# Turning five more residual quarters and the p inputs without TensorE in a two-block transformer kernel

## The chip, the cores and the metric

One Trainium2 chip; the kernel runs on one of its cores. The metric is the device time in microseconds (us) of one execution, as the median of several runs.

## What is computed

Two transformer blocks in fp32 on 256 tokens of width 2048, one after the other. Cut to the projections and the residual stream, which the change touches:

```python
# first block
u = rms_norm(h, ln_mix_pre)                    # "in1": u @ w_in, seven parts of 1024 columns
mixed = concat([o_rec, o_att]) @ w_out         # "out1" (o_rec: HGRN2 recurrence, o_att: dilated attention)
h = h + rms_norm(mixed, ln_mix_post)
y = conv_gated_mlp(rms_norm(h, ln_ffn_pre))    # "up", then "down1", "down1b"
h = h + rms_norm(y, ln_ffn_post)
h = h + (p @ w_pe) * sigmoid(h @ w_pg)         # "pe1"/"pe2" and "pg1"
# second block
z = rms_norm(h, attn_norm_g) @ w_in_2          # "in2", five parts of 1024 columns
h = h + concat([o_diff, o_gmlp]) @ w_out_2     # "out2"
f = rms_norm(h, ffn_norm_g)
h = h + (silu(f @ ffn_w1) * (f @ ffn_w3)) @ ffn_w2   # "glu", then "down2", "down2b"
h = h + (p_2 @ pl_w_up) * sigmoid(h @ pl_w_gate)     # "pg2"
return rms_norm(h, final_norm_g)
```

p and p_2 are 256x256. The products are fp32 accurate: each factor is split into a high and a low fp32r part, and TensorE sums high x high, high x low and low x high.

## The kernel before

**Streams and chunks.** All weights pass through the core once, as 428 chunks of 1 MB (512 rows by 512 columns) in 14 phases (`PHASES`). SyncE (SP) loads a chunk into one of four `raw` buffers (line 350). ScalarE (ACT) rounds it to `w_hi` (`high`, line 781); it may do so for chunk c when TensorE is done with chunk c-2, as there are two `w_hi` buffers. VectorE (DVE) makes `w_lo` = raw - w_hi (`low`, line 1861). TensorE (PE) multiplies the chunk with 24 matmuls of 512 columns (`by_rows`, lines 1422 to 1424). At the program's position j each of ScalarE and VectorE first does `high` or `low` for chunk j+2, and then what its `at` table has for j. All queues are in order: what is written before a `high` or `low` delays it.

**Groups.** A step i of a phase has two groups gr of 512 output columns, each in its own PSUM banks. In the phases of 8 chunks a step, chunks 0 to 3 belong to group 0 and 4 to 7 to group 1, and the chunk number q within a group says which quarter of the left factor (512 of its 2048 rows) it needs. "out2" alone takes the groups by turns: chunk j is group j % 2 and quarter j // 2. `group_free` makes TensorE wait at the first chunk of a group until the banks have been read. In the first step of a projection of the residual, TensorE waits ahead of each quarter for `factor_ready`.

**Turning.** A residual quarter h (two tiles of 128 tokens by 512) must be transposed before it can be a left factor. Two ways exist. On TensorE: `turn` (line 1388), eight 128x128 transposes into PSUM, then `turned_high` on ScalarE (lines 832, 848) and `turned_low` on VectorE (line 1970). Or in blocks: `turn_h` (VectorE turns 32x32 blocks, two instructions, line 1946), `put_h_blocks` (SP stores them to DRAM, line 535), `take_h_blocks` (SP reads them back in another order with four DMAs, line 543), `staged_high` (ScalarE, line 844 or 841) and `staged_low` (VectorE, line 1961 or 1956). Before, "in2" and "glu" take their quarters 0 and 1 in blocks and 2 and 3 on TensorE; "pg2" takes 0 to 2 in blocks and 3 on TensorE. p and p_2 are turned on TensorE by `transpose_p` (line 1408, four transposes each), during "out1" and "down1".

**Other steps touched.** In "in1", `merge(l)` (VectorE, line 2268) puts the scores of one level of the recurrence in place; `level(l+1)` on TensorE (line 1660) waits for it. Ahead of "up", ScalarE sums the squares of the residual's quarters (`row_squares`, line 821), and `token_roots` (line 801) takes the roots. `silu_gate` (line 1137) and `sigmoid` (line 1202) read group banks on ScalarE. `put_h` (line 517) stores the residual to DRAM once the squares are done. `map_evacuation` and `turn_maps` take the query and key groups of "in2" out of PSUM.

Of the kernel before, what the change touches and what calls it, by code (L numbers as in the profile page):

```python
# [30 lines left out]
BEFORE_MAPS = IN1_TURNS + UP_TURNS + 2  # L31
BEFORE_UNITS = BEFORE_MAPS + 4
BEFORE_GLU = IN1_TURNS + UP_TURNS + 10
# [7 lines left out]
TURNED = {"in1": 0, "up": 4, "pg1": 8, "in2": 10, "glu": 12, "pg2": 13}  # L41
H_BLOCKS = {"in2": 2, "glu": 2, "pg2": 3}
H_BLOCKS_BEFORE = {"in2": 0, "glu": 8, "pg2": 21}
# [23 lines left out]
def bucket_runs():  # L67
# [10 lines left out]
    return [(int(bucket[a]), a, b) for a, b in zip(edges, edges[1:])]  # L78

# [23 lines left out]
def two_blocks_program(nc: bass.Bass, t: dict, out: bass.AP):  # L103
    plan = stream_plan()
    ctx = ExitStack()
    with ctx:
# [42 lines left out]
        up_turned_dram = nc.dram_tensor("up_turned_rows", (P, 1024), F32, kind="Internal").ap()  # L149
        h_dram = nc.dram_tensor("h_rows", (3, P, 1024), F32, kind="Internal").ap()  # L150
# [65 lines left out]
        h_turned = {"in2": xw(4096, 1024), "glu": gw(14336, 1024), "pg2": xw(6144, 1024)}  # L216
        h_staged = {"in2": [xw(5120, 1024)] * 2, "glu": [gw(15360, 1024), gw(16384, 1024)], "pg2": [xw(7168, 1024)] * 3}
# [56 lines left out]
        p_in = ff_out[0][:, 0:2, :].rearrange("p a d -> p (a d)")  # L274
# [62 lines left out]
        def _(sp):  # L337
# [14 lines left out]
            def columns(ph, mats, width, kts=KT, at=None, order=None, peel=0, column=None, after=None, by_tiles=False):  # L352
                def body(i):
                    for j in range(plan[ph]["body"]):
# [4 lines left out]
                        gr, q = (j % 2, j // 2) if by_tiles else divmod(j, kts // 4)  # L359
# [97 lines left out]
            def load_p(src):  # L457
                sp.dma_start(p_in.rearrange("p (a d) -> p a d", a=2), src).then_inc(sem("p_landed"), 16)

            def load_second_p(i):  # L460
                sp.wait_ge(sem("up_product"), plan["up"]["iters"])
                load_p(t["p_2"][0, 0].rearrange("(a p) d -> p a d", p=P))
# [67 lines left out]
            def put_h_blocks(ph, q):  # L530

                n = h_block_no(ph, q)
                sp.wait_ge(sem("blocks_turned"), n + 1)
                sp.wait_ge(sem("blocks_loaded"), 64 * n)
                sp.dma_start(up_turned_dram, h_turned[ph]).then_inc(sem("blocks_stored"), 16)

            def take_h_blocks(ph, q):

                sp.wait_ge(sem("blocks_stored"), 16 * (h_block_no(ph, q) + 1))
                if q and ph != "glu":  # L540
                    sp.wait_ge(sem("factor_ready"), FACTOR[ph] + q)
                for j in range(4):
                    sp.dma_start(block_rows(h_staged[ph][q], j), block_column(up_turned_dram, j)).then_inc(sem("blocks_loaded"), 16)

            def at_step(n, f):

                return lambda i: f() if i == n else None

            sp.wait_ge(sem("att_out"), 1)
            load_p(t["p"][0, 0].rearrange("(a p) d -> p a d", p=P))  # L550
            load_row("out1", t["ln_mix_post"])
            columns("out1", [(t["w_out"][0], 0), (t["w_out"][0], 512)], 1024, order=OUT_ORDER)
# [10 lines left out]
                        9: take_h, 11: load_second_p, 13: load_down_row, 14: take_first})  # L563
# [19 lines left out]
            def put_ws(i):  # L583

                if i == 1:
                    sp.wait_ge(sem("ws_turned"), 1)
                    sp.dma_start(up_turned_dram, ws_turned).then_inc(sem("bias_stored"), 16)
# [8 lines left out]
            def put_maps(half):  # L596

                def put(i):
                    if i in (1, 2):
                        n = 2 * (i - 1) + half  # L600
# [5 lines left out]
            def take_maps(half):  # L606

                def take(i):
                    if i in (1, 2):
                        n = 2 * (i - 1) + half  # L610
# [6 lines left out]
                    at={1: put_maps(0), 2: both(take_maps(0), put_ws), 3: take_ws, 5: put_maps(1), 6: take_maps(1)},  # L617
# [14 lines left out]
            columns("out2", [(t["w_out_2"][0], 0), (t["w_out_2"][0], 512)], 1024, peel=2, by_tiles=True,  # L632
# [6 lines left out]
                    at={6: earlier(put_blocks), 7: earlier(take_blocks)})  # L639
# [8 lines left out]
            columns("pg2", [(t["pl_w_gate_2"][0], 0), (t["pl_w_gate_2"][0], 512)], 1024, at={6: load_final_row}, peel=2)  # L648
# [2041 lines left out]
```

## Time and profile before

| | us |
|---|---|
| median of 3 runs (2427.99 to 2428.62) | 2428.26 |
| the profiled execution, its own time | 2428.62 |
| its span in the profile | 2426.5 |
| TensorE busy | 2412.1 (99%) |
| VectorE busy | 1378.0 (57%) |
| ScalarE busy | 1169.1 (48%) |
| GpSimd (POOL) busy | 123.9 (5%) |
| granted TensorE clock | 0.999 |

The span is the profiled stretch; the 2.1 us between it and the execution's own time lie around the program. Busy time of TensorE is modelled (matmuls overlap), so small waits hide in it; they are read from the starts of neighbouring matmuls in the timeline.

### The profile page before, as it was taken

The numbers are of one execution on the slowest core, as the hardware profiler recorded it, in microseconds if no ns is written. First come the engines' busy times: TensorE is split into PE (matmuls) and PEld (weight loads), VectorE is DVE, ScalarE is ACT, GpSimd is POOL, SyncE is SP. The second block draws the span as 40 slices with busy tenths as digits, with TensorE's granted clock in tenths as the row PEclk, the third lists the DMA queues.
The fourth block names the chain that finished last, engine by engine and source line by source line (L and its number), as shares of the span: only waits on it lengthen the run. The fifth ranks groups of instructions, "written<-read, shape, count | busy, mean of one in ns | idle before, by whom it ended". The sixth has DMA issues, their size and how long they took to land.

```text
span 2426.5 us, 27768 instructions
## 1 busy us (share of the span) xinstructions
PE 2412.1 (99%) x11020; PEld 2007.8 (83%) x11020; DVE 1378.0 (57%) x1153; ACT 1169.1 (48%) x1105; POOL 123.9 (5%) x138
## 2 busy tenths in 40 slices
PE   9999999999999999999999999999999999999998
PEld 8888888888888888888888888888888888888886
DVE  6877645656666666444665474654545445444445
ACT  5554554656656565333454464453343433433344
POOL 5000000001111011000000000000010100100000
PEclk9999999999999999999999999999999999999999
DMA  7566555587777778765677755766766767666653
GB/s 258 184 206 198 168 178 188 192 287 238 234 244 252 236 235 255 258 206 196 216 242 252 243 174 173 231 202 209 227 213 214 227 207 224 232 225 214 213 208 122
DMA packets 270353, 526.77 MB, mean 217 GB/s; under 512 B 11914, under 2 KB 42048, under 8 KB 269376
## 3 DMA queue, kind: packets, MB, share of 16 engines
q1 hardware_dynamic: 269824, 524.82, 66.1%
q8 instruction: 60, 0.98, 0.2%
q10 hardware_dynamic: 448, 0.79, 0.1%
q14 instruction: 21, 0.17, 0.0%
HBM read 490.95 MB, written 35.39 MB: 217 GB/s over the span
## 4 chain that ended last, share of the span: by engine, by line
PE 98%; ACT 1%; DVE 0%; issue 0%; DMA 0%; DVEq 0%; SPq 0%; ACTq 0%
PE ps L1422 31%; PE ps L1424 31%; PE ps L1423 31%; PE ps L1415 2%; PE ps L1416 1%; PE ps L1388 1%; PE ps L1660 1%; ACT w_hi L781 0%; PE ps L1675 0%; DVE w_lo L1861 0%; DMA h<-in_x_dram 0%; PE ps L1802 0%; PE ps L1644 0%; PE ps L1681 0%; ACT g_work L821 0%
## 5 line engine op out<-in xcount | busy, mean ns | idle before, releaser
L1861 DVE TENSOR_TENSOR w_lo<-raw,w_hi 128x2048 fp32r<-128x2048 f32 x424 | 980.4, 2312 | 1003.5 <-ACT w_hi L781 1003.3
L781 ACT ACTIVATE w_hi<-raw 128x2048 fp32r<-128x2048 f32 x424 | 812.8, 1917 | 1214.8 <-PE ps L1424 1175.7
L1422 PE MATMUL ps<-w_hi,xa 128*128 128x512 f32 x1856 | 724.4, 390 | 0.5 <-DVE w_lo L1861 0.5
L1424 PE MATMUL ps<-w_hi,xa 128*128 128x512 f32 x1856 | 722.6, 389 | 0.0
L1423 PE MATMUL ps<-w_lo,xa 128*128 128x512 f32 x1856 | 722.5, 389 | 0.0
L1422 PE MATMUL ps<-w_hi,g 128*128 128x512 f32 x1408 | 550.0, 391 | 0.0
L1424 PE MATMUL ps<-w_hi,g 128*128 128x512 f32 x1408 | 548.2, 389 | 0.0
L1423 PE MATMUL ps<-w_lo,g 128*128 128x512 f32 x1408 | 548.0, 389 | 0.0
L1422 PEld LDWEIGHTS ps<-w_hi,xa 128*128 128x128 f32 x1856 | 348.6, 188 | 73.1 <-issue 0.9
L1424 PEld LDWEIGHTS ps<-w_hi,xa 128*128 128x128 f32 x1856 | 348.5, 188 | 72.8
L1423 PEld LDWEIGHTS ps<-w_lo,xa 128*128 128x128 f32 x1856 | 348.6, 188 | 71.2
L1422 PEld LDWEIGHTS ps<-w_hi,g 128*128 128x128 f32 x1408 | 264.4, 188 | 55.5 <-issue 0.9
L1424 PEld LDWEIGHTS ps<-w_hi,g 128*128 128x128 f32 x1408 | 264.4, 188 | 54.8
L1423 PEld LDWEIGHTS ps<-w_lo,g 128*128 128x128 f32 x1408 | 264.5, 188 | 54.3
L1415 PE MATMUL ps<-xa,w_hi 128*128 128x512 f32 x256 | 90.1, 397 | 1.3 <-DVE w_lo L2057 0.7
L754 POOL TENSOR_TENSOR g<-ff,g 128x512 f32 x22 | 37.6, 1728 | 804.9 <-ACT g L1143 804.9
L2420 DVE SCALAR_TENSOR_TENSOR ff<-ff,cols 128x255 f32<-128x255 f32 (+1 forms) x176 | 73.1, 478 | 0.0
L1416 PE MATMUL ps<-xa,w_lo 128*128 128x256 f32 x256 | 71.2, 278 | 0.0
L745 POOL TENSOR_TENSOR ff<-ff 128x1024 f32<-128x1024 f32 x11 | 26.4, 2404 | 742.0 <-DVE ff L2420 742.0
L1415 PEld LDWEIGHTS ps<-xa,w_hi 128*128 128x128 f32 x256 | 48.1, 188 | 13.1 <-issue 1.7
L1416 PEld LDWEIGHTS ps<-xa,w_lo 128*128 128x128 f32 x256 | 48.2, 188 | 0.0
L1122 ACT ACTIVATE ff<-ff,cols 128x256 f32<-128x256 f32 x88 | 45.6, 588 | 1.7 <-ACT ff L1111 1.6
(312 smaller groups left out, 994.5 us busy)
## 6 DMA issues: line engine op xcount, KB each, us to landing
raw<-in_ffn_w_dram SPq DMA_DIRECT2D x132, 1024.0 KB, 5.1
raw<-in_w_in_dram SPq DMA_DIRECT2D x94, 1024.0 KB, 5.2
raw<-in_w_up_dram SPq DMA_DIRECT2D x88, 1024.0 KB, 5.7
raw<-in_w_down_dram SPq DMA_DIRECT2D x44, 1024.0 KB, 5.1
raw<-in_w_out_dram SPq DMA_DIRECT2D x32, 1024.0 KB, 5.1
raw<-in_w_pg_dram SPq DMA_DIRECT2D x16, 1024.0 KB, 6.0
raw<-in_pl_w_gate_dram SPq DMA_DIRECT2D x16, 1024.0 KB, 5.1
up_turned_rows<-h SPq DMA_DIRECT2D x22, 512.0 KB, 3.0
```

The source lines that it names most:

```text
L745: pool.tensor_tensor(ff_sum[1][:, :, :], ff_out[0][:, :, :], ff_out[1][:, :, :], ALU.mult)\
L754: last = pool.tensor_tensor(in_blocks(g[:, bass.ds(i * 4, 4), S + a * P:S + (a + 1) * P]), staged_half(staged, a), in_blocks(g[:, bass.ds( ...
L781: A(w_hi[j % SPLIT][:, :], raw[s][:, :], ACT.Copy).then_inc(sem("w_hi_ready"), 1)
L1122: A(ff_out[gr][:, n, :], ff_sum[gr][:, n, :], ACT.Identity, bias=cols[:, bass.ds(c + col["conv_b"], 1)], scale=cols[:, bass.ds(c + col["co ...
L1388: last = nc.tensor.transpose(bank(turn_bank(q), 2)[:, k * S + a * P:k * S + (a + 1) * P], h_rows[:, a, (4 * q + k) * P:(4 * q + k + 1) * P ...
L1415: mm(ps[:, 4 * gr + n, :], hi[:, k, w], x, start=begin, stop=False)
L1416: return mm(ps[:, 4 * gr + n, 0:S], lo[:, k, w], x[:, 0:S], start=False, stop=end)
L1422: mm(o, high, hi, start=begin, stop=False)
L1423: mm(o, high, lo, start=False, stop=False)
L1424: return mm(o, low, hi, start=False, stop=end)
L1861: V.tensor_tensor(w_lo[j % SPLIT][:, :], raw[j % RAW][:, :], w_hi[j % SPLIT][:, :].bitcast(F32), ALU.subtract).then_inc(sem("w_lo_ready"), 1)
L2420: V.scalar_tensor_tensor(ff_out[gr][:, n, tap:S], ff_sum[gr][:, n, 0:S - tap], cols[:, bass.ds(c, 1)], ff_out[gr][:, n, tap:S], ALU.mult, ...
```

## The change

It moves eight pieces of TensorE work to VectorE, ScalarE and DMA or changes when helpers run:

- Quarters 2 and 3 of "in2" and "glu" and quarter 3 of "pg2" are turned in blocks. The five `turn` calls go, with `turned_high` and `turned_low`; `turn_h`, `put_h_blocks`, `take_h_blocks`, `staged_high`, `staged_low` come.
- The first step of "in2", "glu" and "pg2" takes its column groups by turns (`in_turn`), on all queues. The evacuation of their group 0 moves from chunk 3 to chunk 6.
- p and p_2 are turned in blocks (`turn_p`, `put_p`, `take_p`); `embed` and `embed_parts` read the staged copy.
- `merge(1)` and `merge(2)` run ahead of `low` at their positions (a `before` table) and not after it.
- The last of the three late `row_squares("up")` and `token_roots("up")` run behind `high` for chunk 3 of "up" and not ahead of it.

```diff
+def in_turn(ph, i):
+    return ph == "out2" or ph in ("in2", "glu", "pg2") and isinstance(i, int) and i == 0
...
+            def put_p(n):
+                sp.wait_ge(sem("p_turned"), n)
+                sp.dma_start(p_dram, p_turned[n - 1]).then_inc(sem("p_landed"), 16)
+            def take_p(n):
+                sp.wait_ge(sem("p_landed"), 96 * n - 64)
+                for j in range(4):
+                    column = bass.AP(p_dram.tensor, p_dram.offset + P * j, [[512, 32], [32 * 512, 4], [1, P]])
+                    sp.dma_start(block_rows(p_in[n - 1], j), column).then_inc(sem("p_landed"), 16)
...
             columns("in2", ..., peel=5,
-                    at={1: put_maps(0), 2: both(take_maps(0), put_ws), 3: take_ws, 5: put_maps(1), 6: take_maps(1)},
+                    at={1: put_maps(2), 2: both(take_maps(2), put_ws),
+                        3: both(at_step(0, lambda: put_h_blocks("in2", 2)), take_ws),
+                        4: both(at_step(0, lambda: take_h_blocks("in2", 2)), put_maps(0)),
+                        5: both(take_maps(0), put_maps(3)),
+                        6: lambda i: (at_step(0, lambda: put_h_blocks("in2", 3))(i), put_maps(1)(i), take_maps(3)(i)),
+                        7: both(at_step(0, lambda: take_h_blocks("in2", 3)), take_maps(1))},
...
             columns("glu", ..., peel=2,
-                    at={6: earlier(put_blocks), 7: earlier(take_blocks)})
+                    at={4: at_step(0, lambda: put_h_blocks("glu", 2)), 5: at_step(0, lambda: take_h_blocks("glu", 2)),
+                        6: lambda i: put_h_blocks("glu", 3) if isinstance(i, int) and i == 0 else put_blocks(i),
+                        7: lambda i: take_h_blocks("glu", 3) if isinstance(i, int) and i == 0 else take_blocks(i)})
...
-            columns("pg2", ..., at={6: load_final_row}, peel=2)
+            columns("pg2", ..., peel=2,
+                    at={5: at_step(0, lambda: put_h_blocks("pg2", 3)),
+                        6: both(at_step(0, lambda: take_h_blocks("pg2", 3)), load_final_row)})
...  ScalarE
-            for q in range(1, 4):
-                row_squares("up", q)
+            row_squares("up", 1)
+            row_squares("up", 2)
+            def last_squares():
+                row_squares("up", 3)
+                token_roots("up")
...
-                0: lambda: (turned_high("in2", 3), row_squares("in2", 3)),
+                0: lambda: (staged_high("in2", 2), row_squares("in2", 3)),
                 1: lambda: token_roots("in2"),
-                3: lambda: map_evacuation(0),
+                3: lambda: staged_high("in2", 3),
+                6: lambda: map_evacuation(0),
...
-            stream("glu", {0: first(lambda: (turned_high("glu", 3), row_squares("glu", 3))),
-                           1: first(lambda: token_roots("glu")), 2: earlier_glu, 3: silu_gate}, peel=1)
+            stream("glu", {0: first(lambda: row_squares("glu", 3)),
+                           1: first(lambda: (token_roots("glu"), staged_high("glu", 2))), 2: earlier_glu,
+                           3: lambda i: staged_high("glu", 3) if isinstance(i, int) and i == 0 else silu_gate(i),
+                           6: first(lambda: silu_gate(0))}, peel=1)
...  TensorE
-                        gr, q = (j % 2, j // 2) if ph == "out2" else divmod(j, per)
+                        gr, q = (j % 2, j // 2) if in_turn(ph, i) else divmod(j, per)
...
-                   inside={(0, 2): lambda: turn("glu", 2), (1, 0): lambda: turn("glu", 3)})
-            stream("pg2", ..., unroll=True, inside={(1, 2): lambda: turn("pg2", 3)})
+            stream("pg2", ..., unroll=True)
...  VectorE
-            stream("in1", evac_first, unroll=True, at=positions({
+            stream("in1", evac_first, unroll=True, before=positions({23: lambda: merge(1), 26: lambda: merge(2)}), at=positions({
...
-                0: lambda: (turned_low("in2", 3), row_sums("in2")),
+                0: lambda: (turn_h("in2", 3), staged_low("in2", 2), row_sums("in2")),
                 1: lambda: norm_scale("in2"),
+                3: lambda: staged_low("in2", 3),
...
-                   at={0: first(lambda: (turned_low("glu", 3), row_sums("glu"))), 1: first(lambda: norm_scale("glu"))})
+                   at={0: first(lambda: row_sums("glu")), 1: first(lambda: (norm_scale("glu"), staged_low("glu", 2))),
+                       3: first(lambda: staged_low("glu", 3))})
```

## Rows read from the trace of the kernel before

**Rows 1.** The page: busy time by engine (part 1), the chain by engine (part 4).

```profile
PE 2412.1 (99%) x11020; PEld 2007.8 (83%) x11020; DVE 1378.0 (57%) x1153; ACT 1169.1 (48%) x1105; POOL 123.9 (5%) x138
...
PE 98%; ACT 1%; DVE 0%; issue 0%; DMA 0%; DVEq 0%; SPq 0%; ACTq 0%
```

**Rows 2.** Waits of TensorE for merge: who for whom, us in total, times, longest.

```profile
PE ps L1660 <- DVE g_work L2268: 0.6, 2, 0.3
```

**Rows 3.** The chain of work in order of time: start us, us, what.

```profile
383.14 0.44 PE ps L1408 x4
...
1274.13 0.87 PE ps L1388 x8
...
2337.26 0.87 PE ps L1388 x8
```

**Rows 4.** Groups by line, TensorE's transposes: count, busy us, mean ns, idle before.

```profile
L1388 PE MATMUL ps<-ident,h 128*128 128x128 f32 x116 | 16.2, 272 | 0.0
```

**Rows 5.** Timeline of TensorE in "in1" and "up": start us, us, what, idle before.

```profile
159.79 0.39 PE L1424 MATMUL ps<-w_hi,xa 128*128 128x512 f32 x1
160.49 2.02 PE L1660 MATMUL ps<-g_work 128*128 128x128 f32 x16 [0.31 <-DVE g_work L2268]
...
199.91 0.39 PE L1424 MATMUL ps<-w_hi,xa 128*128 128x512 f32 x1
200.13 1.95 PE L1660 MATMUL ps<-g_work 128*128 128x128 f32 x16
...
479.61 0.39 PE L1424 MATMUL ps<-w_hi,xa 128*128 128x512 f32 x1
480.45 0.47 PE L1422 MATMUL ps<-w_hi,xa 128*128 128x512 f32 x1 [0.46 <-DVE w_lo L1861]
```

**Rows 6.** Timeline of ScalarE at the starts of "up", "in2" and "glu".

```profile
476.08 1.90 ACT L781 ACTIVATE w_hi<-raw 128x2048 fp32r<-128x2048 f32 x1
...
1250.07 1.70 ACT L844 ACTIVATE g<-xa_work,cols 128x256 fp32r<-128x256 f32 x4
...
1291.44 1.92 ACT L781 ACTIVATE w_hi<-raw 128x2048 fp32r<-128x2048 f32 x1 [2.67 <-PE ps L1424]
...
1603.88 1.92 ACT L781 ACTIVATE w_hi<-raw 128x2048 fp32r<-128x2048 f32 x1 [3.52 <-PE ps L1424]
1609.32 1.92 ACT L781 ACTIVATE w_hi<-raw 128x2048 fp32r<-128x2048 f32 x1 [3.52 <-PE ps L1424]
...
1624.21 1.28 ACT L801 ACT_TABLE_LOAD   x1
1625.51 0.30 ACT L801 ACTIVATE tok<-tok,eps 128x2 f32<-128x2 f32 x1
...
1636.11 1.27 ACT L1137 ACTIVATE ff<-ps,tok 128x512 f32<-128x512 f32 x2
```

**Rows 7.** Timeline of VectorE: merge in "in1"; block turn, staged low and low around "in2".

```profile
159.00 1.35 DVE L2268 COPY_PREDICATED g_work<-g_work,ps 128x512 f32<-128x512 uint32 x2
...
1251.18 1.30 DVE L1946 STREAM_TRANSPOSE xa_work<-h 128x512 f32<-128x512 f32 x2
...
1256.62 2.19 DVE L1961 SCALAR_TENSOR_TENSOR g<-xa_work,cols,g 128x128 fp32r<-128x128 f32 x8
...
1293.78 2.29 DVE L1861 TENSOR_TENSOR w_lo<-raw,w_hi 128x2048 fp32r<-128x2048 f32 x1
```

**Rows 8.** Timeline of SP's queue: two stores of turned blocks in "out2".

```profile
1565.84 0.34 SPq L535 DMA_DIRECT2D up_turned_rows<-g_work  x1
...
1574.90 0.34 SPq L535 DMA_DIRECT2D up_turned_rows<-g_work  x1
```

**Rows 9.** SP's waits in total: the second store waited for the first's blocks.

```profile
SPq L534 <- DMA g_work<-up_turned_rows: 3.7, 1, 3.7
```

**Rows 10.** Line 543, the four DMAs that take the blocks back, all 28.

```profile
DMA to landing us min/median/max: 2.6/4.1/7.0
```

**Rows 11.** DMA issues of 484 to 485 us in "up": KB each, us to landing.

```profile
raw<-in_w_up_dram SPq DMA_DIRECT2D x1, 1024.0 KB, 11.2
```

More of the change, by code:

```diff
@@ L40 @@
 GAIN_ROW_NO = {"out1": 1, "down1": 2, "out": 3}
-TURNED = {"in1": 0, "up": 4, "pg1": 8, "in2": 10, "glu": 12, "pg2": 13}
-H_BLOCKS = {"in2": 2, "glu": 2, "pg2": 3}
-H_BLOCKS_BEFORE = {"in2": 0, "glu": 8, "pg2": 21}
+TURNED = {"in1": 0, "up": 4, "pg1": 8}
+H_BLOCKS_BEFORE = {"in2": 0, "glu": 10, "pg2": 25}
 SPREAD = {"in1": 1}
@@ L1058, in embed @@
             def embed(n):
-                act.wait_ge(sem("p_transposed"), n)
-                A(p_x[:, :, 0:S], tiles(bank(7)), ACT.Copy).then_inc(sem("p_high"), 1)
+                act.wait_ge(sem("p_landed"), 96 * n)
+                for a in range(2):
+                    last = A(in_blocks(p_x[:, :, a * P:(a + 1) * P]), staged_half(p_in[n - 1], a), ACT.Copy)
+                last.then_inc(sem("p_high"), 1)
             def embed_group(ph, n):
@@ L1131, in silu_gate @@
             def silu_gate(i):
-                act.wait_ge(sem("chunks_multiplied"), done("glu", i, 3))
+                act.wait_ge(sem("chunks_multiplied"), done("glu", i, 6 if in_turn("glu", i) else 3))
                 act.wait_ge(sem("glu_scale_ready"), 1)
@@ L1198, in sigmoid @@
             def sigmoid(ph, n):
-                act.wait_ge(sem("chunks_multiplied"), done(ph, n // 2, 4 * (n % 2) + 3))
+                act.wait_ge(sem("chunks_multiplied"), done(ph, n // 2, 6 + n if in_turn(ph, n // 2) else 4 * (n % 2) + 3))
                 if n >= 2:
@@ L1207, in _ @@
                 4: lambda i: (row_squares("in2", 2 * i), steps({1: lambda: staged_high("in2", 1)})(i)),
-                5: steps({1: lambda: turned_high("in2", 2)}),
                 7: steps({0: lambda: sigmoid("pg1", 1)})})
@@ L1213, in map_evacuation @@
             def map_evacuation(n):
-                act.wait_ge(sem("chunks_multiplied"), done("in2", n // 2, 4 * (n % 2) + 3))
+                act.wait_ge(sem("chunks_multiplied"), done("in2", n // 2, 6 + n if n < 2 else 4 * (n % 2) + 3))
                 act.wait_ge(sem("in2_scale_ready"), 1)
@@ L1400, in spread_scale @@
                 last.then_inc(sem("scale_spread"), 1)
-            def transpose_p(ph, n):
-                pe.wait_ge(sem("p_landed"), 16 * n)
-                pe.wait_ge(sem("banks_read"), plan[ph]["group"])
-                for k in range(2):
-                    for a in range(2):
-                        last = nc.tensor.transpose(bank(7)[:, k * S + a * P:k * S + (a + 1) * P],
-                                                   p_in[:, a * S + k * P:a * S + (k + 1) * P], ident[:, :])
-                last.then_inc(sem("p_transposed"), 1)
             def by_columns(gr, n, k, x, hi, lo, begin, end):
@@ L1772, in _ @@
             stream("pg1", g, ("factor_ready", FACTOR["pg1"]), unroll=True,
-                   inside={(0, 2): lambda: turn("pg1", 2), (1, 0): lambda: turn("pg1", 3)},
-                   at={6: steps({1: lambda: turn("in2", 2)})})
+                   inside={(0, 2): lambda: turn("pg1", 2), (1, 0): lambda: turn("pg1", 3)})
             def late_maps(n):
@@ L1826, in turn_diff @@
                     last.then_inc(sem("diff_turned"), 1)
-            stream("in2", g_high, ("factor_ready", FACTOR["in2"]), inside={(1, 2): lambda: turn("in2", 3)}, at=positions({
+            stream("in2", g_high, ("factor_ready", FACTOR["in2"]), at=positions({
                 18: lambda: late_maps(0),
```

128 lines of the change are left out of this document (71 added, 57 removed).

## The prediction

> **What bounds the kernel.** I read the page first: TensorE is busy for 99% of the span and is 98% of the chain that ended last, so time is won only where TensorE issues less or waits less [rows 1]. Next, TensorE's waits: after the opening they come to three places, twice a level of the recurrence that waits for merge [rows 2] and once chunk 3 of "up" that waits for w_lo [rows 5]. Then the chain in order of time, which gives each transposition as a piece on the path [rows 3], and the timelines around the five places, for what is covered and with what margin.
>
> The frame for all margins is the chunk. ScalarE's copies for successive chunks start 5.44 us apart (1603.88, 1609.32) because each waits for TensorE's end of the chunk two before [rows 6]. The copy is 1.92 us [rows 6] and w_lo 2.29 us [rows 7], together 4.2 us, so the pair has 5.44 - 4.2 = 1.2 us to spare before TensorE waits. Besides, ScalarE has 3.5 us and VectorE 3.15 us a chunk for everything else.
>
> **Taken off TensorE.** Eight transposes are a piece of 0.87 us on the chain, four of p are 0.44 us [rows 3]. Five turns go (1274.13, then at 1294, 1612 and 1616, and 2337.26): 5 x 0.87 = 4.35 us. Both p: 2 x 0.44 = 0.88 us. Nothing of this lay beside other TensorE work, so 5.2 us is the sure part.
>
> What the row shows is a step of 0.87 / 8 = 109 ns between transposes [rows 3], while one takes 272 ns from start to end [rows 4]. The Trainium skill (TensorE: Matmul & The Clock Gate, Part 4: PE-mode transpose) gives a transpose about 275 ns in one kernel's context. By that price 48 transposes would be 13.2 us. The trace agrees with 275 ns as a duration, and its steps say that they overlap.
>
> **Merges.** The matmuls of level 2 start 0.70 us after the last matmul before them (159.79 to 160.49); where nothing is late the same step is 0.22 us (199.91 to 200.13) [rows 5]. So a late merge costs 0.48 us, and there are two [rows 2]: 0.95 us. Merge takes 1.35 us and starts behind low [rows 7]; ahead of low it ends 2.2 us sooner, far more than needed. Behind it now wait low for chunks 25 and 28, up to 1.35 us later. Their cover is the level itself: TensorE does its 16 matmuls (about 1.8 us from 160.49 [rows 5]) before it needs the chunk. Without that cover it would cost 1.35 - 1.2, some 0.15 us each. I take 0.95 won; the bounds are 0 (w_lo becomes late in merge's place) and 0.95.
>
> **Squares of "up".** Chunk 3 starts 0.84 us after the matmul before it (479.61 to 480.45) where matmuls step by 0.23 us: 0.61 us lost [rows 5]. The reason is ScalarE's copy at 476.08, which ran without idle time behind three quarters' squares and a root [rows 6]. One quarter of squares and the root are some 1.7 us, so the copy starts when TensorE's chunk 1 ends, at about 474.7, and w_lo is done at 474.7 + 4.2 = 478.9, before 479.84. Gain 0.61 us. Late next: the squares end near 478.0, and the root waits for VectorE's sum behind low (478.9) and ends at 479.3; the next copy is due at 480.1. SP's store of the residual waits for the squares, 2.3 us longer, and holds the weight load behind it until about 479.8. ScalarE needs that load at 491; the slowest landing in this stretch was 11.2 us [rows 11], so it just fits. Bounds: 0 and 0.61.
>
> **Added to "in2".** Per quarter VectorE gets a block turn of 1.30 us and a staged low of 2.19 us [rows 7], ScalarE 1.70 us [rows 6], SP five DMAs. The narrowest place is VectorE at chunk 0: low at 1293.78, then turn of quarter 3, staged low of quarter 2, a small sum, and low for chunk 3. 1293.78 + 2.29 + 1.30 + 2.19 + 0.16 + 2.29 = 1302.0 [rows 7]. TensorE, whose chunk 1 starts about 0.2 us before the copy that the end of chunk 0 releases (1291.44 [rows 6]), and without the transposes, needs chunk 3 at 1291.2 + 2 x 5.44 = 1302.1. It fits by 0.1 us; the removed transposes were the old cushion. Cost: 0 taken, up to 0.5 us if each step is a tenth of a microsecond longer. Group 1 is now opened at chunk 1 and not 4; its banks are read by a sigmoid at the end of "pg1", which is over before chunk 1. The maps' evacuation at chunk 6 has one chunk (5.44 us) until the bank is wanted and needs a copy and two activations (1.92 + about 1.25). Behind them, turn, store and take of the maps queue on SP at positions 4 to 7 of the next step; that step is unchanged from there.
>
> **Added to "glu".** At chunk 1 ScalarE must fit table load, root and staged high between two copies: 1.28 + 0.30 + 1.70 = 3.28 us in 3.5 us [rows 6]. Silu moves to chunk 6: copy, table load, two activations, 1.92 + 1.28 + 1.27 = 4.5 us [rows 6], against 5.44 us until chunk 8 wants group 0. Both fit, by 0.2 us (and the 1.2 us behind it) and by about 0.7 us. "pg2" has the same shape with a shorter sigmoid.
>
> **The round trip.** From a store at 1565.84 to the next at 1574.90, which had waited for the first's blocks [rows 8, 9], are 9.1 us: turned blocks out, back and landed. In "glu" quarter 2's turn ends at 1603.88 + 1.92 + 2.29 + 1.30 = 1609.4; quarter 3's store waits for quarter 2's blocks, so quarter 3 is there at 1609.4 + 2 x 9.1 = 1627.6. ScalarE takes it after its copy at 1609.32 + 4 x 5.44 = 1631.1, that is at 1633.0 [rows 6]. Margin 5.4 us. In "in2": 1293.78 + 2.29 + 1.30 + 9.1 = 1306.5 against 1291.44 + 3 x 5.44 + 1.92 = 1309.7 [rows 6, 7], margin 3.2 us. In "pg2" one trip from 5.5 us after the end of "down2b" against 23.7 us: 9 us. Turns by groups give this margin: quarter 3 is wanted at chunk 6 and not 3. Weight loads queued behind the puts and takes come up to 4 us later than they could; they have some 17 us from issue to use and landed in 11.2 us at the worst [rows 11].
>
> For p, VectorE gets two block turns of half the length (at most 0.65 us each), ScalarE and VectorE copies split in two, a chunk or more after the blocks' round trip: 0.
>
> **Sum.** 4.35 + 0.88 + 0.95 + 0.61 = 6.8 us, nothing given back. The profiled execution took 2428.62 us (span 2426.5 and 2.1 around it), 0.36 above the median; it would go to 2421.8, its span to 2419.7. From the median: 2428.26 - 6.8 = **2421.5 us**.
>
> **Rivals.**
> - *The narrow stretches bite.* VectorE at chunk 0 of "in2" (0.1 us of margin), ScalarE in "glu" (0.2 and 0.7), the bank handed over late in "glu" and "pg2". For: the margins are near the precision of the rows. Against: a late step costs only its excess. Four places at 0 to 0.8 us: 2422.0 to 2424.5, likeliest 2422.7.
> - *The small stalls only change their name.* Merge and squares stay late for another reason, and only the transposes are won: 2428.26 - 5.2 = 2423.0.
> - *A slow round trip makes it slower.* ScalarE waits for blocks at chunk 3 and holds the next copy. With a trip of T, "glu" loses 2T - 24.8 (23.6 us from 1609.4 to 1633.0 and 1.2 spare) and "in2" T - 13.5; "pg2" nothing below 19 us. It eats the whole gain at T = 15.0 us and is slower by 0.2% from 16.7 us. Twice the measured trip, 18.2 us, gives 54.6 - 38.3 = 16.3 us: 2428.26 - 6.8 + 16.3 = 2437.8. For: takes have landed as late as 7.0 us after issue [rows 10]. Against: the trip measured is 9.1 us.
> - *A transpose costs its whole duration.* 48 x 0.272 = 13.1 us [rows 4] and 1.55 for the stalls: 2413.6. Against: the 0.87 us pieces.
>
> The Trainium skill (VectorE: DVE Perf Modes, The three transpose paths) speaks against this change in this very place: a 128x128 transpose belongs on TensorE, and a DMA that transposes by strides is far slower than the hardware path. By that rule the third rival holds. The trace does not bear it out, since here VectorE turns the 32x32 blocks and the DMA moves whole runs.
>
> **How the numbers follow.** Forecast 60% (2421.1 to 2422.0). Narrow stretches 20%, a quarter of it above 2423.4. Change of name 8%. Slow trip 6%. Whole duration 1%. The other 5% is a wait that I have not seen, between 2423 and 2429. The range must reach over the first three cases: 2420.6 to 2424.6 leaves out the slow trip, the whole duration and most of the unseen, some 12%. A measurement of this kernel tells about 0.2% (4.9 us) from no change: faster means below 2423.4, which is 60 + 15 + 6 (of the 8) + 1 = 82%. Within 0.2% gets 12%, slower 6%.
>
> **What would show it.** No transposes on lines 1388 from "in2" on, none of p; level 2 and 3 start 0.22 us after the matmul before them; chunk 3 of "up" starts without a gap; TensorE has no step above 0.3 us at chunks 2 and 3 of "in2", chunks 4, 6 and 8 of "glu" and "pg2". The prediction is wrong if w_lo waits of TensorE appear there, if ScalarE's staged high waits for a DMA, or if a weight copy waits for its raw chunk.

## The result and the profile after

| | us |
|---|---|
| before, median of 8 runs beside it (2427.88 to 2428.87) | 2428.05 |
| after, median of 8 runs (2420.03 to 2421.28) | 2420.23 |
| ratio, 95% interval | 0.9968 [0.9959, 0.9977] |
| forecast, range | 2421.5, 2420.6 to 2424.6 |
| the profiled execution of after, its span | 2420.66, 2418.9 |

The change saves 7.8 us where 6.8 were forecast, and the result lies 0.4 us under the range. The page of the kernel after, busy time by engine and the chain by engine, answers to [rows 1]:

```profile
PE 2405.1 (99%) x10972; PEld 2001.0 (83%) x10972; DVE 1388.1 (57%) x1186; ACT 1170.1 (48%) x1108; POOL 126.1 (5%) x138
...
PE 99%; ACT 1%; DVE 0%; DMA 0%; issue 0%; DVEq 0%; SPq 0%; ACTq 0%
```

TensorE has 48 instructions fewer, eight for each of five turns and four for each p, and it is still the whole chain. VectorE got 10 us and ScalarE 1 us more, in time that TensorE hides. The waits of TensorE after (who for whom, us in total, times, longest), against [rows 2] and [rows 5]:

```profile
PE ps L1645 <- POOL g_work L735: 2.2, 1, 2.2
PE ps L1656 <- DMA h<-in_x_dram: 1.0, 2, 0.6
PE ps L1446 <- DVE w_lo L2087: 0.8, 1, 0.8
PE ps L1446 <- DVE w_lo L2100: 0.5, 1, 0.5
```

All four lie in the first 17 us. The waits for merge and for chunk 3 of "up" are gone, and no new wait has come. TensorE's timeline where level 2 follows the matmuls of "in1" (start us, us, what, idle time before), after:

```profile
159.60 0.39 PE L1455 MATMUL ps<-w_hi,xa 128*128 128x512 f32 x1
159.83 1.95 PE L1691 MATMUL ps<-g_work 128*128 128x128 f32 x16
161.53 0.48 PE L1453 MATMUL ps<-w_hi,xa 128*128 128x512 f32 x1
161.84 0.40 PE L1454 MATMUL ps<-w_lo,xa 128*128 128x512 f32 x1
```

The level starts 0.23 us after the matmul before it. Before, the step was 0.70 [rows 5].

**Where the gain comes from.** VectorE makes w_lo for a chunk when ScalarE has copied it, and ScalarE copies it when TensorE is through with the chunk two before, so the starts of w_lo for the same chunk in the two traces show how far TensorE is ahead. These are steady values, read some chunks behind each place:

| behind | w_lo starts, before | after | ahead | step |
|---|---|---|---|---|
| opening, chunk 3 of "in1" | 26.35 | 26.16 | 0.19 | 0.19 |
| both merges, "in1" | 188.74 | 187.40 | 1.34 | 1.15 |
| p, "out1" | 391.10 | 389.28 | 1.82 | 0.48 |
| squares, chunk 6 of "up" | 493.66 | 491.11 | 2.55 | 0.7 |
| second p, "down1" | 1000.27 | 997.25 | 3.02 | 0.47 |
| two turns, "in2" | 1459.23 | 1454.39 | 4.84 | 1.8 |
| two turns, "glu" | 1645.71 | 1639.06 | 6.65 | 1.8 |
| one turn, "pg2" | 2342.93 | 2335.51 | 7.42 | 0.9 |

(The last step is from 6.52, the value in "down2": one matmul at 2110.14 took 0.30 us to the next start in this execution and the next ones were slow too, which cost 0.12 us; the profile of block_40 below, with the same program there, doesn't have it. In some loops neighbouring chunks alternate by 0.1 to 0.3 us.) The 0.19 of the opening is no part of the gain: the start of w_lo for that chunk lies between 25.34 and 26.78 us in all the profiles of this document, without order. Without it the parts give 7.2 us. The spans differ by 2426.5 - 2418.9 = 7.6.

### The profile page after: what moved, and what is told of

Same layout as the page of the kernel before. It is cut to its first block, busy times and chain, and to the rows that moved or that the text cites. A ratio compares the mean times of both kernels' runs of the same rounds, so it can differ in the third digit from the quotient of the medians.

```text
span 2418.9 us, 27753 instructions
## 1 busy us (share of the span) xinstructions
PE 2405.1 (99%) x10972; PEld 2001.0 (83%) x10972; DVE 1388.1 (57%) x1186; ACT 1170.1 (48%) x1108; POOL 126.1 (5%) x138
## 4 chain that ended last, share of the span: by engine, by line
PE 99%; ACT 1%; DVE 0%; DMA 0%; issue 0%; DVEq 0%; SPq 0%; ACTq 0%
PE ps L1453 31%; PE ps L1455 31%; PE ps L1454 31%; PE ps L1446 2%; PE ps L1447 1%; PE ps L1691 1%; PE ps L1429 0%; PE ps L1706 0%; DMA h<-in_x_dram 0%; ACT w_hi L812 0%; PE ps L1832 0%; PE ps L1675 0%; PE ps L1712 0%; PE ps L1742 0%; DVE w_lo L1890 0%
```

## The experiments

Throughout, "path" is the difference of such w_lo starts in the profiled executions. The times are medians, with the ratio to before and its interval, and "outside" is the mean over the runs of a run's time less its span. The median of before beside these kernels was itself between 2427.84 and 2428.08 us, so medians of different series compare to about 0.2 us. Where the question is one of a tenth of a microsecond, the path decides and not the median.

### Parts by themselves

**merges_squares** is before with the two merges and the squares moved (and with the squares VectorE's `row_sums` and `norm_scale`, one chunk later each, as in the changed kernel):

```diff
-                 23: lambda: merge(1), ... 26: lambda: (merge(2), attended()),
+  stream("in1", ..., before=positions({23: lambda: merge(1), 26: lambda: merge(2)}), ...)
-            for q in range(1, 4): row_squares("up", q)
+            row_squares("up", 1); row_squares("up", 2)     # quarter 3 and the root behind high for chunk 3
```

> The kernel before with only the two merges and the squares of "up" moved. Theory A, the terms as the prediction had them: 2 x 0.48 + 0.61 = 1.55 us less than before. Theory B, a wait of TensorE costs its gap and in addition about 0.08 us, because the matmul behind an interruption steps 0.31 us and not 0.23: 2 x 0.56 + 0.69 = 1.8 us less. Theory C, part of the unexplained 1.0 us has nothing to do with TensorE's path: then this kernel also shows a shorter time outside its span.

2426.21 us, ratio 0.9993 [0.9984, 1.0002], 1.64 under before beside it (2427.85), which can't tell 1.55 from 1.8. Path: 1.16 us for the merges, 0.7 us for the squares, so theory B.

**quarters_only** is the changed kernel with merges, squares and both p as before:

```diff
-            for a in range(2): last = A(in_blocks(p_x[...]), staged_half(p_in[n - 1], a), ACT.Copy)
+            A(p_x[:, :, 0:S], tiles(bank(7)), ACT.Copy)     # p transposed on TensorE; merges and squares as before
```

> The changed kernel with merges, squares and p as before, so only the five quarters turned in blocks and the column groups by turns. Theory A (eight transposes cost 0.87 us): 4.35 us less than before. Theory B (0.90 us, with the slower steps behind them): 4.5 us less. If the groups by turns or the block turning give or cost something of their own, it is neither of the two. Theory C: the saving is 4.9 us or more, of which 0.35 lies outside the span.

2423.21 us, ratio 0.9981 [0.9972, 0.999]. Path: "in2" 1.8, "glu" 1.8, "pg2" 0.90, together 4.5 us, so theory B. The median is 4.64 under before beside it (2427.85); with the 0.38 outside the span, measured below, taken off it is 4.26, nearer to theory A, but within 0.3 us of both.

**p_on_tensor** is the changed kernel with both p transposed on TensorE again (`transpose_p` at position 4 of "out1" and 9 of "down1"):

> The changed kernel with p and p_2 turned on TensorE as before. Theory A: 0.88 us more than the changed kernel, so 7.8 - 0.9 = 6.9 us less than before. Theory B: 2 x 0.47 = 0.94 us more, 6.9 us less than before as well (the times can't tell these two apart, the starts of the weight copies in the trace can: 0.44 or 0.47 each). Theory C: taking p off TensorE gave more than 1.2 us.

2421.03 us, ratio 0.9972 [0.9961, 0.9983], 0.8 us over the changed kernel's median and by the ratios 1.0. Path: 0.47 us for each p.

What follows: on the path the parts add up. A turn is worth 0.90 us and not 0.87, p 0.47 and not 0.44, a merge 0.57 and not 0.48, the squares 0.7 and not 0.61. Each term is a few hundredths to a tenth too small.

### What an interruption of the matmuls costs

The three next kernels add 40 idle transposes to "down2b" of the changed kernel, which go to free PSUM banks and which nothing reads: in one piece, in five pieces of 8, or in twenty of 2.

```diff
-            stream("down2b", g, ("glu_low", 0), unroll=True)
+            def spare_turns(n):
+                for k in range(n):
+                    nc.tensor.transpose(bank(4 + k // 4 % 4)[:, k % 4 * P:(k % 4 + 1) * P], ones[:, :], ident[:, :])
+            stream("down2b", g, ("glu_low", 0), unroll=True, inside={(1, 0): lambda: spare_turns(40)})
```

> The changed kernel with 40 idle 128x128 transposes (into unused banks) in one piece at chunk 1 of "down2b". Theory A (109 ns each): 4.36 us more than the changed kernel. Theory B (about 0.099 us each and 0.10 us for the interruption): 4.06 us more. The rival by which a transpose costs its duration of 272 ns: 10.9 us.

> The same 40 idle transposes in five pieces of 8, at the heads of chunks 1 to 5 of "down2b". Theory A: 4.36 us. Theory B: 5 x 0.9 = 4.5 us.

> The same 40 idle transposes in twenty pieces of 2, four to each of the chunks 1 to 5 of "down2b". Theory A: 4.36 us, as the number of transposes is the same. Theory B: 40 x 0.099 + 20 x 0.10 = 6.0 us.

| | median | ratio to before | path lost |
|---|---|---|---|
| one piece of 40 | 2424.81 | 0.9987 [0.9977, 0.9997] | 4.40 |
| five of 8 | 2425.06 | 0.9988 [0.9978, 0.9997] | 4.54 |
| twenty of 2 | 2425.36 | 0.9988 [0.9979, 0.9998] | 4.95 |

TensorE's timeline around the first piece of 8 in the kernel with five, and its group of all 40 (line, names, count, busy us, mean ns):

```profile
2207.98 0.39 PE L1455 MATMUL ps<-w_hi,g 128*128 128x512 f32 x1
2208.21 1.03 PE L1872 MATMUL ps<-ident,ones 128*128 128x128 f32 x8
2209.00 0.48 PE L1453 MATMUL ps<-w_hi,g 128*128 128x512 f32 x1
2209.32 0.39 PE L1454 MATMUL ps<-w_lo,g 128*128 128x512 f32 x1
```

```profile
L1872 PE MATMUL ps<-ident,ones 128*128 128x128 f32 x40 | 5.2, 272 | 0.0
```

Eight transposes last 1.03 us from first start to last end, but the next matmul starts 0.79 us after them. That matmul then takes 0.32 us to the next start where 0.227 is the rule, and three or four behind it 0.23 to 0.24. Three runs give two prices: 0.109 us for each transpose and 0.03 us for each piece (4.39, 4.51 and 4.96 us against the 4.40, 4.54 and 4.95 measured). A turn is then 8 x 0.109 + 0.03 = 0.90 us and p 4 x 0.109 + 0.03 = 0.47, as found. Many small pieces do cost more, but the price that the rival put on a piece was three times too high.

A stall has the same tail. TensorE's timeline of before, behind level 2 and at chunk 3 of "up":

```profile
162.27 0.48 PE L1422 MATMUL ps<-w_hi,xa 128*128 128x512 f32 x1
162.59 0.40 PE L1423 MATMUL ps<-w_lo,xa 128*128 128x512 f32 x1
...
480.76 0.39 PE L1423 MATMUL ps<-w_lo,xa 128*128 128x512 f32 x1
```

From 160.49 [rows 5] to 162.27 the level takes 1.78 us, and 1.70 in the kernel after: with the 0.48 of the step that is 0.56 us a merge. (The slow step behind the level, 162.27 to 162.59, is no part of this: after the change it is there too, 161.53 to 161.84.) In "up" the matmul of 480.45 [rows 5] takes 0.31 us to the next start, 0.08 over the rule: 0.61 + 0.08 = 0.69.

### The narrowest place

**vector_plus** adds one sum on VectorE, which nothing reads, at chunk 0 of "in2" in the changed kernel:

```diff
+            def spare_sum():
+                V.tensor_reduce(lb[:, 0:4], over_tiles(scale[:, :], 4), AX.X, ALU.add)
-                0: lambda: (turn_h("in2", 3), staged_low("in2", 2), row_sums("in2")),
+                0: lambda: (turn_h("in2", 3), spare_sum(), staged_low("in2", 2), row_sums("in2")),
```

> The changed kernel with one more sum of 1024 elements per lane on VectorE at chunk 0 of "in2", between turn_h and staged_low; nothing reads its result. It takes about 1.2 us and stands ahead of low for chunk 3. The record put the spare time of VectorE there at 0.1 us, so by it TensorE would wait 1.1 us, and the kernel would lose 1.1 to 1.2. The changed trace has low for chunk 3 ending at 1297.72 and the first matmul that needs it at about 1298.3: 0.6 us spare, so a wait of 0.6 us and a loss of 0.6 to 0.7 (a wait costs some 0.08 us more than its gap, in the merges): 2420.9 to 2421.0. Rival, that VectorE's order is no limit here (another wait ends last): 0.

2420.93 us, ratio 0.9971 [0.9959, 0.9983], 0.70 over the changed kernel; path 0.7 us. VectorE at chunk 0 of "in2" in the changed kernel:

```profile
1289.87 2.29 DVE L1890 TENSOR_TENSOR w_lo<-raw,w_hi 128x2048 fp32r<-128x2048 f32 x1
1292.08 1.30 DVE L1975 STREAM_TRANSPOSE xa_work<-h 128x512 f32<-128x512 f32 x2
1293.30 2.15 DVE L1990 SCALAR_TENSOR_TENSOR g<-xa_work,cols,g 128x128 fp32r<-128x128 f32 x8
1295.37 0.15 DVE L1908 TENSOR_REDUCE tok<-tok 128x2 f32<-128x8 f32 x1
1295.44 2.28 DVE L1890 TENSOR_TENSOR w_lo<-raw,w_hi 128x2048 fp32r<-128x2048 f32 x1
```

and with the sum, VectorE's added line and w_lo for chunk 3, and TensorE's matmul that waited for it:

```profile
1293.09 1.18 DVE L2619 TENSOR_REDUCE lb<-scale 128x4 f32<-128x1024 f32 x1
...
1296.35 2.28 DVE L1890 TENSOR_TENSOR w_lo<-raw,w_hi 128x2048 fp32r<-128x2048 f32 x1
```

```profile
1298.68 0.50 PE L1453 MATMUL ps<-w_hi,g 128*128 128x512 f32 x1 [0.44 <-DVE w_lo L1890]
```

The last row is TensorE's first step of 0.83 us (from 1297.85) instead of 0.23, so it waits 0.60 us. The theory of 0.6 us of spare time holds. The prediction had 0.1: it added durations, but VectorE starts an instruction 0.07 to 0.10 us before the one ahead of it ends in the records (1292.08 against 1289.87 + 2.29 = 1292.16), at each step of this chain, and 1297.72 less 1289.87 is 7.85 us where the sum had 8.2. The need, too, came 0.1 us later than it had reckoned: 1298.30, 8.43 us behind the start of that low, and not 8.3.

### What the order by turns buys

**glu_by_groups** is the changed kernel with the first step of "glu" by groups again, its quarters still turned in blocks:

```diff
-    return ph == "out2" or ph in ("in2", "glu", "pg2") and isinstance(i, int) and i == 0
+    return ph == "out2" or ph in ("in2", "pg2") and isinstance(i, int) and i == 0
-                           1: first(lambda: (token_roots("glu"), staged_high("glu", 2))), ... 3: ... staged_high("glu", 3)
+                           0: ... staged_high("glu", 2), 1: first(lambda: (staged_high("glu", 3), token_roots("glu")))
```

> The changed kernel with the first step of "glu" by groups again, as in before, but its quarters 2 and 3 still turned in blocks. TensorE then needs quarter 2 at chunk 2 and quarter 3 at chunk 3, not at chunks 4 and 6. In the changed trace the store of quarter 3 starts at 1613.5 and ScalarE starts its copy at 1628.1, when it comes to it; the data is there 9.0 us after the store, at 1622.5, and high and low parts (1.7 and 2.2 us) end near 1627. By groups quarter 3 is needed at the fourth chunk of the step, which TensorE starts about 16.5 us after the step begins. Theory (the order by turns is what hides the round trip): TensorE stands at chunk 2 or 3 for 4 to 8 us, and the loss is 4 to 8 us, 2424.2 to 2428.2. Rival (the round trip was early enough anyway, and the order by turns buys nothing): 0 to 0.5 us.

2430.15 us (2426.95 to 2432.28, the widest spread of all kernels here), ratio to before 1.0007 [0.9998, 1.0016]: 9.9 us over the changed kernel, and all of the gain gone. The profiled execution took 2430.94, and on its path 11.2 us are lost. TensorE's new waits (us in total, times, longest), and its timeline behind each of the two:

```profile
PE ps L1451 <- DVE xa L1988: 6.5, 2, 3.3
```

```profile
1617.74 0.79 PE L1451 MATMUL ps<-w_hi,xa 128*128 128x512 f32 x1 [3.30 <-DVE xa L1988]
1618.34 0.63 PE L1452 MATMUL ps<-w_lo,xa 128*128 128x512 f32 x1
1618.76 0.63 PE L1453 MATMUL ps<-w_hi,xa 128*128 128x512 f32 x1
...
1629.22 0.50 PE L1451 MATMUL ps<-w_hi,xa 128*128 128x512 f32 x1 [3.17 <-DVE xa L1988]
1629.56 0.39 PE L1452 MATMUL ps<-w_lo,xa 128*128 128x512 f32 x1
1629.79 0.39 PE L1453 MATMUL ps<-w_hi,xa 128*128 128x512 f32 x1
1630.02 0.58 PE L1451 MATMUL ps<-w_hi,xa 128*128 128x512 f32 x1
1630.39 0.63 PE L1452 MATMUL ps<-w_lo,xa 128*128 128x512 f32 x1
```

The matmuls behind the first wait step by 0.43 us and not 0.23 at once, those behind the second from the fourth on. The same kernel by stretches (busy time of each engine, then the granted clock, DMA's share and GB/s):

```profile
1608.00:1614.00 6.00, 6.00 (x28) 4.99 (x27) 3.41 (x3) 2.15 (x2) 0.00 (x0) 1.00 1.08 294
1618.00:1623.00 5.00, 5.00 (x12) 3.87 (x13) 2.29 (x1) 0.49 (x1) 0.00 (x0) 0.50 0.95 245
1624.00:1626.00 2.00, 2.00 (x9) 1.33 (x8) 0.00 (x0) 0.77 (x2) 0.00 (x0) 1.00 0.77 286
1630.00:1633.00 3.00, 3.00 (x9) 2.33 (x8) 2.29 (x1) 0.35 (x1) 0.00 (x0) 0.51 0.00 0
1634.00:1640.00 6.00, 6.00 (x28) 4.96 (x27) 1.39 (x1) 3.31 (x3) 0.00 (x0) 1.00 0.52 170
```

The granted clock is 0.50, that is 1.2 GHz and not 2.4, for 5.3 us after the first wait, and for about 3.6 us that begin 0.8 us after the second. 12 steps take 5.29 us (1617.74 to 1623.03) instead of 12 x 0.227 = 2.72, and 9 take 3.64 (1630.02 to 1633.66) instead of 2.04: 4.2 us lost to the clock on top of 6.5 of waiting; that is 10.7 of the 11.2 on the path. The expectation named only the waits, and so its 4 to 8 us was short. The Trainium skill (TensorE: Matmul & The Clock Gate, HAM oscillation) describes this: a wait for data sends the engine back to its lower clock, and the next stretch starts there. The window from 1618 on agrees; behind the second wait three matmuls still step by 0.23 to 0.34 us before the clock falls.

### A fourth projection

**pg1_too** carries the change to "pg1", quarters 2 and 3:

```diff
+    ph in ("pg1", "in2", "glu", "pg2") and isinstance(i, int) and i == 0
-            turned_low("pg1", 2)
+            turn_h("pg1", 2)
             low("pg1", 0, SPLIT)
-            turned_low("pg1", 3)
+            turn_h("pg1", 3)
```

> The changed kernel with the same change in "pg1" too: quarters 2 and 3 turned in blocks, the first step by turns, silu's counterpart there (the sigmoid of group 0) and the gate moved from chunk 3 to chunk 6, and the blocks of "in2" quarters 0 and 1 stored one to three chunks later. Theory A (a turn is 0.90 us of TensorE's path wherever the round trip is hidden): 2 x 0.90 = 1.8 us on the path, 2418.4. Quarter 3 comes back at about 1217.5 and its low part is done near 1224 by the chain of VectorE, TensorE needs it at 1228.6. Rival (the blocks of "in2" quarter 1 come late: its load starts only after the low part of quarter 0): TensorE waits at chunk 2 of "in2" for up to 2 us, and the gain is nothing: 2420 to 2421.

2429.87 us, ratio to before 1.0006 [0.9997, 1.0015]: slower than theory and rival both had it. TensorE's new waits:

```profile
PE ps L1455 <- DVE w_lo L1891: 10.0, 4, 3.9
```

SP's queue in "pg1" of this kernel, VectorE there, and the landing times of all stores of line 554:

```profile
1194.31 0.34 SPq L487 DMA_DIRECT2D embeds<-g_work  x1
...
1199.65 0.35 SPq L554 DMA_DIRECT2D up_turned_rows<-ff  x1
```

```profile
1200.73 2.29 DVE L1891 TENSOR_TENSOR w_lo<-raw,w_hi 128x2048 fp32r<-128x2048 f32 x1 [1.10 <-ACT w_hi L813]
...
1210.11 1.30 DVE L1976 STREAM_TRANSPOSE ff<-h 128x512 f32<-128x512 f32 x2 [7.09 <-DMA up_turned_rows<-ff]
```

```profile
DMA to landing us min/median/max: 3.0/3.3/10.4
```

One chunk shows the price of the first turn: in the changed kernel the w_lo of 1200.73 starts at 1201.54, and up to there this kernel was 0.09 us behind it, so it has won 0.90. After that the waits hide the path. The store of quarter 2 took 10.4 us and not 3.3: a store of 2 MB (1194.31) and the weight loads were under way. VectorE's turn of quarter 3 waited for it, and low for chunk 3 of "pg1" stood behind that turn. TensorE stood for 3.9 us ahead of 1213.64, and its granted clock from 1210 to 1220 was 0.83. Later the read of "in2" quarter 1, issued at 1271.63 behind the rows for "in2", was there only when ScalarE took it at 1284.13. This is the slow round trip of the prediction's third rival, 15.2 us (1199.65 to 1214.86), in a place where DMA is busy for 99% (1195 to 1211).

**pg1_last** turns quarter 3 alone in blocks, with nothing of the chunk stream behind the slow store, and reads "in2" quarter 1 back ahead of the row loads:

> The changed kernel with quarter 3 alone of "pg1" turned in blocks, its first step by turns, and the blocks of "in2" quarter 1 read back ahead of the loads of bias and rows, into a buffer of their own. In the kernel that turned quarters 2 and 3 of "pg1" the store of quarter 2 at 1199.65 sat behind five 1 MB loads and a store of 2 MB and its data came back after 15.2 us; low for chunk 3 of "pg1" stood behind the turn of quarter 3, which waited for that store; and the read of "in2" quarter 1 was behind the row loads and landed 12.5 us after its issue. Here nothing of the chunk stream stands behind that store. Theory (a turn is 0.90 us where its round trip is hidden, 15 us and all): one turn, 0.90 us on the path, 2419.3; the low part of quarter 3 near 1222, needed at 1228.6. Rival (the later gate of group 0 makes the blocks of "in2" late again): TensorE stands in "in2" and the kernel is over 2420.3.

2421.80 us, ratio 0.9974 [0.9964, 0.9985]. On the path "pg1" gained 0.89 us (0.48 to 1.37 ahead of the changed kernel), and "in2" gave back 3.3, of these 3.0 in its first step. The rival held.

**pg1_mended** moves the two helpers to which I put that down:

```diff
-            take_h_blocks("in2", 1)
             sp.wait_ge(sem("pe_stored"), 32)
...
+            take_h_blocks("in2", 1)          # behind the loads of bias and rows
-                       5: steps({1: lambda: staged_low("in2", 1)}), 6: steps({1: lambda: turn_h("in2", 2)}),
+                       5: steps({1: lambda: (staged_low("in2", 1), turn_h("in2", 2))}),
```

> The kernel before it (quarter 3 of "pg1" in blocks) with two helpers put elsewhere: turn_h for "in2" quarter 2 one chunk earlier (it started at 1281.24, and at 1275.37 in the changed kernel), and the read of "in2" quarter 1 behind the loads of bias and rows, so that these don't wait for its store (SP came to the first load of "in2" at 1266.45, and at 1262.63 in the changed kernel). Theory (the price of 0.90 us per turn was there, 0.89 on the path of "pg1", and these two transfers gave 3.3 us back): no new wait in "in2", 0.9 us under the changed kernel, 2419.3. Rival (the quarters' round trips and the row loads fill DMA in this stretch, whatever the order): TensorE waits again in "in2", 1 to 3 us, 2420.3 to 2422.3.

2419.56 us (2419.32 to 2421.13), ratio 0.9967 [0.9955, 0.9979]: 0.67 under the changed kernel's median, the lowest of all here, though the intervals overlap. On the path "pg1" gains 0.89 again; of the 3.3 us only 0.3 are left, with one wait of 0.4 us for w_lo at 1433.40 in "in2". Both helpers moved at once, so the record doesn't say which of them mattered. So the price of 0.90 holds in a projection that the change left alone.

### The time outside the span

The profiled execution of before had 2.1 us outside its span, and that of after 2420.66 - 2418.9 = 1.8. I had taken it as fixed. **dram_tensor_only** declares the new DRAM tensor in before and doesn't use it:

> The kernel before with nothing but the declaration of the DRAM tensor that the change adds, unused. The profiled executions take 2.1 us more than their span before and with merges and squares moved, and 1.75 us with the quarters turned in blocks. If the declaration is what differs, this kernel has 1.75 us outside its span and is 0.35 us faster than before; if it is something of the quarters' instructions, it has 2.1 us and the time of before.

**pg2_only** and **glu_only** are before with that one projection's part of the change:

> Before, with quarter 3 of "pg2" alone turned in blocks and the first step of "pg2" taken by turns; nothing else of the change. Theory A (a turn costs TensorE its path of 0.90 us, and the time outside the span is a property that comes with one projection's part of the change): the VectorE starts of "pg2" move ahead of before by 0.9 us at one step and by nothing elsewhere. The time outside the span has been 2.13 us in before, in a kernel with merges and squares alone, and in one with an unused DRAM tensor, and 1.74 us in every kernel with the quarters in blocks: if the part in "pg2" (the end of the program) brings it, this kernel has 1.74 and is 0.9 + 0.38 = 1.3 us under before (2426.7); if another part brings it, 2.13 and 0.9 us under before (2427.1). Theory B (the time outside falls with the number of transposes or of PSUM turns in all): about 0.08 us of it here, for one turn of five.

> Before, with quarters 2 and 3 of "glu" alone turned in blocks and the first step of "glu" taken by turns. Theory A: 2 x 0.90 = 1.8 us on the path, all of it between chunks 0 and 8 of "glu" and the step before; time outside the span either 2.13 (then 2426.2) or 1.74 us (then 2425.9). Theory B (outside falls with the number of turns): 0.15 us of it, two turns of five.

**glu_order_only** takes only the order by turns in "glu"; **sp_copies** gives SP ten more DMAs in the first step of "glu", and **sp_waits** gives it 60 more waits on a semaphore that has long been set:

```diff
+                        for n in range(60): sp.wait_ge(sem("att_out"), 1)
```

> Before, with the first step of "glu" taking its groups by turns and silu's first half at chunk 6, all turns still on TensorE. Theory A (the order by itself moves nothing; it only hides the round trip): TensorE's path as in before, span 2425.9. The time outside the span has been 2.12 in before and 1.78 us in the kernel that also turns quarters 2 and 3 of "glu" in blocks. Theory C (the order brings the 0.35 us outside): 1.78 us outside, 2427.7. Theory D (the stores and loads of the blocks bring it): 2.12 us outside, 2428.0.

> Before, with ten more DMAs issued by SP in the first step of "glu" (two lots of five, as many as two quarters in blocks issue there), each a copy of 32 KB from an input to a spare DRAM tensor that nothing reads. TensorE's path as in before. Theory D (the time outside the span falls with SP's own program, as DMAs are added to it): 1.75 to 1.8 us outside and 2427.7. Theory C or E (it is something else in the quarters' part): 2.12 us outside, 2428.0.

> Before, with 60 more waits of SP in the first step of "glu", all on a semaphore that has been set long before. They take SP some us ahead of one load, which has a chunk's time to spare. Theory D1 (the length of SP's program is what moves the time outside the span, whatever is in it): 1.75 to 1.8 us outside, 2427.7. Theory D2 (it is the number of DMAs): 2.12 us outside and 2428.0. If the ten copies show 2.12 as well, both fall.

| kernel | runs | median | outside | path saved |
|---|---|---|---|---|
| before | 33 | 2428.08 | 2.12 | |
| merges_squares | 11 | 2426.21 | 2.11 | 1.9 |
| dram_tensor_only | 10 | 2428.01 | 2.13 | 0 |
| glu_order_only | 11 | 2428.05 | 2.12 | 0 |
| sp_copies | 11 | 2427.99 | 2.13 | 0 |
| sp_waits | 11 | 2427.98 | 2.12 | 0 |
| pg2_only | 11 | 2426.89 | 2.04 | 0.90 |
| glu_only | 11 | 2426.24 | 1.78 | 1.8 |
| quarters_only | 11 | 2423.21 | 1.74 | 4.5 |
| after | 8 | 2420.23 | 1.76 | 7.2 |

(The standard error of the means outside is 0.01 to 0.02. A median here stands beside a before of its own series, 2427.85 to 2428.08; the first row is one of these.) Turning the quarters of "glu" in blocks takes 0.35 us off the time outside the span, and all of the quarters 0.38. It has not merely gone over into the span's opening: w_lo for chunk 3 of "in1" starts at 25.98 us on the mean of the 12 profiles with quarters 2 and 3 of "glu" in blocks and at 26.03 on that of the 7 others. The median of glu_only alone, 1.8 us under before beside it where path and time outside give 2.15, doesn't show it. The order by itself, more DMAs, and a longer program of SP don't change the time outside, nor do 40 transposes more on TensorE, which leave the changed kernel at 1.74 to 1.75. It isn't in proportion to the turns either: two turns in "glu" bring 0.35, one in "pg2" 0.08, and five 0.38. What does it stays open; whether it lies at the loading or at the ending of the program was not tried.

## Why the prediction was right and wrong

- **What bounds the kernel:** right. TensorE's chain is what shortened, place by place, and 10 us more of VectorE and 6.3 MB more of DMA (526.8 to 533.1) cost nothing.
- **Taken off TensorE:** the mechanism held, the size was off. The 0.87 us pieces of the chain were taken as the whole cost of a turn. By the w_lo starts it is 0.90, and p 0.47: 5 x 0.90 + 2 x 0.475 = 5.45 us, not 5.2.
- **Merges and squares:** both stalls went and nothing took their place, but the step was priced at its gap alone. 1.15 and 0.7 us were there for 0.95 and 0.61, 0.3 us more in all, as the matmuls behind a stall start slower. The prediction gave 0.95 and 0.61 as upper bounds as well.
- **Nothing given back:** right, with other margins. VectorE at chunk 0 of "in2" had 0.6 us and not 0.1. In "glu" ScalarE was idle for 0.31 us (table load at 1617.29, staged high 1618.79, next copy 1620.80) where 0.2 was said. The fall-back of up to 0.8 us at these places, a fifth of the chance, did not come.
- **The round trip:** right. The same two stores as [rows 8], after:

```profile
1604.52 0.34 SPq L554 DMA_DIRECT2D up_turned_rows<-g_work  x1
...
1613.53 0.34 SPq L554 DMA_DIRECT2D up_turned_rows<-g_work  x1
```

  9.0 us against the 9.1 used, and ScalarE took quarter 3 of "glu" at 1628.06, when it came to it, without a wait. The third rival, a trip of 15 us or more, came when the change was carried to "pg1": there VectorE's next turn waited for the slow store, with w_lo behind it.
- **The stated rule.** The Trainium skill (VectorE: DVE Perf Modes, Rules for kernel authors) would have left the transposition on TensorE. The trace does not bear it out here: a quarter in blocks takes 3.5 us of VectorE, 1.7 of ScalarE and a trip, where the turn took 0.90 us of the bounding engine, 1.66 of VectorE and 1.55 of ScalarE, and all of what came is hidden.
- **The step that failed is the sum.** Each of its terms was the gap or the piece alone, without the slower matmuls behind it: 7.3 us by the parts against 6.8. Next to that it took the 2.1 us around the span as a constant, without a row for it, and 0.36 us of the gain are there, for a cause that stays open. The rest of the 1.27 us between forecast and result is 0.2 us in the median of before (2428.26 then, 2428.05 beside the result) and 0.2 that I can't assign, within what the opening differs by from run to run. Of these only the first half microsecond is shown on TensorE's path.
- **The range** reached 0.9 us below the forecast and 3.1 above. The bounds worked out for its terms were all costs that might appear, and for the 0.9 no row was given. Nothing but the price of whole durations, at 1%, stood above the terms taken, though a stall's tail stood in the timeline that was read for its gap.

## What to carry to other kernels

Price an interruption of a stream of matmuls by the starts of work a few chunks behind it, not by its own gap: the matmuls that follow start slower, and that was 3 to 20% of the terms here. Here a left factor was turned off the bounding engine at no cost where the order of its use left time for the trip (9 us in "glu"; in "pg1", with DMA busy for 99%, it took 15 and made the kernel with two quarters slower); what such a step cost when it was late was not its wait alone, as the clock fell behind waits of 3.2 and 3.3 us. Where a forecast stands or falls with half a microsecond, give the gains upper bounds too.

## What was not expected of the hardware

- Behind a stall, a piece of transposes or a level of the recurrence the first matmul of 512 columns takes 0.31 to 0.32 us to the next start and three or four more 0.23 to 0.24, against 0.227: 0.08 us and a little more each time. Behind the level it is so with and without a stall ahead.
- Two waits of 3.3 and 3.2 us brought TensorE to 1.2 GHz for 5.3 and 3.6 us, 4.2 us lost beside the 6.5 of the waits. A wait of 1.8 us in the kernel pg1_last shows no such fall (granted clock 1.00 from 1300 to 1304).
- In the kernel pg1_too a store of 512 KB landed in 3.3 us at the median and in 10.4 with a 2 MB store and weight loads under way ahead of it.
- The time outside the profiled span is not fixed: 2.11 to 2.13 us in before and five variants of it, 1.73 to 1.78 in every kernel with quarters 2 and 3 of "glu" in blocks.
